# Latent attention and forward recurrence laid between the last input projections, backward recurrence behind them in two sets of tiles

### What is the reference?

```python
def second_block(...):
        h = rms_norm(x, g_mix[l])
        z = h @ w_in[l]
        c_q, c_kv, k_r, hq, hf_f, hf_b, hi, hg = jnp.split(z, IN_SPLITS, axis=-1)
        a = mla(c_q, c_kv, k_r, cos, sin, g_qa[l], g_kva[l], w_qb[l], w_kvb[l], g_qn[l], g_kn[l])
        r = hgrn2(hq, hf_f, hf_b, hi, hg, lower_bounds[l], g_hgo[l])
        x = x + jnp.concatenate([a, r], axis=-1) @ w_o[l]
...
def mla(...):        # 4 heads; 128 + 64 (rotary) columns in q and k, 128 in v
    q = (rms_norm(c_q, g_qa) @ w_qb).reshape(B, S, MLA_HEADS, QK_HEAD)
    kv = (rms_norm(c_kv, g_kva) @ w_kvb).reshape(B, S, MLA_HEADS, QK_NOPE + V_HEAD)
...
    q = rms_norm(q, g_qn)
    k = rms_norm(k, g_kn)
...                  # rotary on the last 64 columns of q and k
    return blocked_attention(q, k, v)      # full softmax, no mask
...
def hgrn2(...):      # k = 1 - f, log f, for each direction; chunks of 64 tokens
    o_f = gla_chunkwise(q, k_f, v, lf_f)
    o_b = gla_chunkwise(q[:, :, ::-1], k_b[:, :, ::-1], v[:, :, ::-1], lf_b[:, :, ::-1])[:, :, ::-1]
    o = rms_norm((o_f + o_b).transpose(0, 2, 1, 3), g_out).reshape(B, S, HG_WIDTH)
    return o * jax.nn.silu(hg)
```

### What was edited?

- The input projections come in the order cq, ckv, kr, v; then all latent projections (queries, rotary parts two heads at a time, keys, values 512 columns wide), whose per-head sums and roots are taken once for all heads; then q, forward gates, backward gates and output gates in tiles of 256 columns.
- The attention goes in 8 units: one query tile (128 rows) of two heads. Each unit's scores, transposes and values stand between 12 groups of three matmuls of the last six projection tiles. Of the forward recurrence's 28 steps, up to 4 stand in each unit.
- The scales of the keys go through a small buffer in DRAM and come back broadcast over partitions, in place of four products with diagonals.
- The residual stream is stored to DRAM before and loaded back before `mix_o`, and the forward recurrence works in its tiles.
- Behind the last projection the backward recurrence runs alone, four heads with a lag of 5 of 12 steps, in two sets of tiles in turn. The attention's half of the first two `mix_o` tiles (16 groups of three matmuls) stands between its steps.

```diff
-        forward = Scan(0, [E[5], E[7], E[10], E[11], E[12], E[17]], B[4], B[5])
-        backward = Scan(1, A[14:16] + Z[0:4], B[6], B[7])
-        for h in range(HG_HEADS):
-            for stage in ("logs", "sums_f", "sums_b", "exps", "operands", "pairs", "states"):
-                rec_steps.append((stage, h))
-            rec_steps.append(("outputs", h))
-        rec_steps += [("tail", HG_HEADS, n) for n in range(7)]
...
-        for r, a in zip_longest(rec_steps, att_steps):
-            MIXER += [s for s in (r, a) if s is not None]
+        forward = Scan(0, X[0:6], B[6], B[7], 0)
+        backward = (Scan(1, A[0:6], B[2], B[3], 1), Scan(1, A[6:12], B[4], B[5], 2))
+        scan_of = lambda way, h: backward[h % 2] if way else forward
+        REC = ("logs", "sums", "exps", "operands", "pairs", "states", "outputs")
+        z_units = [("lin", i, b, k) for i in range(mla_first, mla_last + 1) for b in range(2) for k in range(DT)]
...
+        for u in range(UNITS):
+            MIXER.append(("scores", u))
+            lin(4)
+            if u:
+                MIXER.append(("turn", u - 1, 0))
+            MIXER.append(("exp", u))
+            rec_next()
+            lin(3)
+            if u:
+                MIXER.append(("turn", u - 1, 1))
+            rec_next()
+            lin(3 if u else 1)
+            MIXER.append(("divide", u))
+            if u:
+                MIXER.append(("values", u - 1))
+            rec_next()
+            lin(2 if u else 0)
+            if u:
+                MIXER.append(("out", u - 1))
+            rec_next()
...
+        MIXER += list(rec)
+        mix_units = iter([("mix", c, b, k) for c in range(2) for k in range(MLA_HEADS) for b in range(2)])
+        back = {h: [("rec", stage, 1, h) for stage in REC] + [("fin", n, h) for n in range(1, 6)] for h in range(HG_HEADS)}
+        LAG = 5
+        for n in range(LAG * (HG_HEADS - 1) + len(REC) + 5):
+            for h in range(HG_HEADS):
+                if 0 <= n - LAG * h < len(back[h]):
+                    MIXER.append(back[h][n - LAG * h])
+            if n >= 2:
+                MIXER.extend(u for _, u in zip(range(1), mix_units))
...
+            def z_unit(i, b, k):
+                pos, c = place_of[i] + b, slice(b * P, (b + 1) * P)
+                wh, wl = w_tile(i, False), w_tile(i, True)
...
+                e.matmul(bank_at(pos)[:, :], wh[:, k, c], H_hi[k], start=k == 0, stop=False)
...
+                e.matmul(bank_at(pos)[:, :], wl[:, k, c], H_hi[k], start=False, stop=False)
+                ins = e.matmul(bank_at(pos)[:, :], wh[:, k, c], H_lo[k], start=False, stop=k == DT - 1)
...
+            def mla_scores(u):
+                q = slice(u % TT * P, (u % TT + 1) * P)
...
+                    e.matmul(B[2 + hh][:, :], qn[h][:, q], kn[h], start=True, stop=False)
...
+                    ins = e.matmul(B[2 + hh][:, :], qr[h // 2][r, q], kr[r, :], start=False, stop=True)
...
             def rec_old(sc, h):
+                old = sc.before(h)
                 if sc.fwd:
-                    return [("fwd_moved", h - 1), ("rec_chain", 0, h - 1)] if h else [("kr_rotated",)]
-                return [("rec_added", h - 1), ("rec_scaled", h - 1)] if h else [("centred", 3, DT - 1)]
+                    return [("fwd_moved", old), ("rec_chain", 0, old)] if h else [("keys_moved",), ("mods", len(SEGS) - 1)]
+                if old is None:
+                    return [("mla_lo", UNITS - 1), ("mla_pt", UNITS - 1, 1)] if h else [("mla_max", UNITS - 1)]
+                return [("rec_added", old), ("rec_scaled", old)]
```

More of the change, by code:

```diff
@@ L50, in constant_table @@
     h = ROPE // 2
-    for m in range(h):
+    for m in [r + m for r in (0, ROPE) for m in range(h)]:
         t[m + h, C_ROT + m] = -1
@@ L55, in constant_table @@
     f = (np.float32(10000.0) ** (-np.arange(0, ROPE, 2, dtype=np.float32) / np.float32(ROPE))).astype(np.float32)
-    t[0:h, C_FREQ] = f
-    t[h:ROPE, C_FREQ] = f
+    t[:, C_FREQ] = np.tile(f, P // h)
+    for n in range(2):
+        t[n * ROPE:(n + 1) * ROPE, C_HALF + n] = 1
     half, pair = P // 2, np.zeros((P, PAIR_COLS), np.float32)
@@ new lines, in program, with lin, rec_next @@
+        MIXER, units = [], iter(z_units)
+        def lin(n):
+            MIXER.extend(u for _, u in zip(range(n), units))
+        rec = iter([("rec", stage, 0, h) for h in range(HG_HEADS) for stage in REC])
+        def rec_next():
+            MIXER.extend(u for _, u in zip(range(1), rec))
+        for u in range(UNITS):
[18 more added lines that the diff above has]
+            rec_next()
@@ L552, in sync_program @@
                         *mark(p_landed, "p"))
-                for k in range(ahead + 1):
-                    load_w(i + k)
+                load_w(i + 3)
+                if i == where["z_ff"][0]:
+                    for s in due(seen, ("keys_moved",)):
+                        e.wait_ge(*s)
+                    e.dma_start(key_scales.rearrange("h (i p) -> (h i) p", p=P), diag[0:HT, 0:P]).then_inc(*mark(keys_stored, "keys_stored"))
+                    load_keys(0)
+                if i == where["z_fb"][0]:
+                    load_keys(1)
                 load_mod(FIRST_STEPS + i + 1)
@@ new lines, in mla_values_in @@
+            def mla_values_in(ti):
+                pos, c = place_of[CKV] + TT + ti, slice(ti * P, (ti + 1) * P)
+                wh, wl = (w_tile(CKV, x)[:, :, MLA_HEADS * NOPE:] for x in (False, True))
+                for k in range(2):
+                    for s in due(seen, emptied(pos), ("hi", CKV), ("lo", CKV)):
+                        e.wait_ge(*s)
+                    e.matmul(bank_at(pos)[:, :], lat_hi[2 + k][:, c], wh[:, k, :], start=k == 0, stop=False)
+                    e.matmul(bank_at(pos)[:, :], lat_hi[2 + k][:, c], wl[:, k, :], start=False, stop=False)
+                    ins = e.matmul(bank_at(pos)[:, :], lat_lo[2 + k][:, c], wh[:, k, :], start=False, stop=k == 1)
+                ins.then_inc(*mark(bank_full, "full", pos))
@@ new lines, in mla_norm @@
+            def mla_norm(n):
+                kind, x = PROJ[n]
+                for s in due(seen, ("mla_sq", n), ("normed", 3, DT - 1)):
+                    e.wait_ge(*s)
+                c = {"q": x, "r": 2 * x, "k": MLA_HEADS + x}[kind] * TT
+                for i in range(TT):
+                    sums, picked = (B[6][:, c + i:c + i + TT + 1:TT], cst[:, C_HALF:C_HALF + 2]) if kind == "r" else (B[6][:, c + i:c + i + 1], ones_col)
+                    ins = e.matmul(sums, sq_ring[n % 2][:, i * P:(i + 1) * P], picked, start=n == 0 and i == 0, stop=kind != "q",
+                                   skip_group_check=True)
+                ins.then_inc(*mark(sums_full, "mla_sums", n))
@@ new lines, in tensor_program @@
+            take(CQ)
+            for n in range(6):
+                mla_project(n)
+                if n:
+                    mla_norm(n - 1)
+            marks.table[("used", CQ)] = marks.table[("full", proj_pos(5))]
+            take(CKV)
+            for n in range(6, 10):
+                mla_project(n)
+                mla_norm(n - 1)
+            for ti in range(TT):
+                mla_values_in(ti)
+                if ti == 0:
+                    mla_norm(9)
+            marks.table[("used", CKV)] = marks.table[("full", place_of[CKV] + 2 * TT - 1)]
@@ new lines, in tensor_program @@
+            for step in MIXER:
+                if step[0] == "scores":
+                    mla_scores(step[1])
+                elif step[0] == "turn":
+                    mla_turn(*step[1:])
+                elif step[0] == "values":
+                    mla_values(step[1])
+                elif step[0] == "lin":
+                    z_unit(*step[1:])
+                elif step[0] == "mix":
+                    mix_unit(*step[1:])
+                elif step[0] == "fin":
+                    rec_finish(*step[1:])
+                elif step[0] == "rec":
+                    _, stage, way, h = step
+                    if stage == "pairs":
+                        rec_pairs(scan_of(way, h), h)
+                    elif stage == "states":
+                        rec_states(scan_of(way, h), h)
+                    elif stage == "outputs":
+                        rec_output(scan_of(way, h), h)
@@ new lines, in scalar_program @@
+            for b in range(2):
+                empty(place_of[i] + b, lat[2 + b], ACT.Copy, ("lat", 2 + b))
+            for s in due(seen, ("l_shifted",)):
+                e.wait_ge(*s)
+            e.activation(le0, le0, ACT.Exp).then_inc(*mark(act_curve, "l_exp"))
+            e.activation(le1, le1, ACT.Exp).then_inc(*mark(act_curve, "l_exp"))
+            latent_squares(1)
+            latent_root(0)
+            i = where["z_kr"][0]
+            take(i)
+            empty(place_of[i], kr, ACT.Copy, ("kr",))
@@ new lines, in scalar_program, with value_in @@
+            latent_root(1)
+            latent_split(0)
+            def value_in(j):
+                i = where["z_v"][j]
+                take(i)
```

(170 more changed lines are left out.)

715 lines of the change are left out of this document (253 added, 462 removed).

### What did one profiled run look like?

One profiled execution on the slowest core, in us unless ns is written; L12 is line 12 of the kernel. 1 busy time (PEld: TensorE's weight loads), 2 busy tenths in 40 slices (PEclk: granted clock), 3 DMA queues, 4 the chain that ended last, 5 costly groups with the idle time before them and its releaser, 6 DMA issues. The chain is left out here.

```text
span 2213.5 us, 24090 instructions
## 1 busy us (share of the span) xinstructions
PE 2079.5 (94%) x9916; PEld 1687.0 (76%) x9916; DVE 995.9 (45%) x1360; ACT 680.0 (31%) x917; POOL 353.4 (16%) x279
## 2 busy tenths in 40 slices
PE   4999899999989999899999989998887999999988
PEld 3888788888867877678888877886554788888877
DVE  5656744554463454542222254234665332232343
ACT  2222222122233444232222224343333232223242
POOL 2202410001142010330001031010211110001120
PEclk8999799999999999999999987997887999999999
DMA  8554355655322321122233212220000233232230
GB/s 317 191 197 166 118 184 179 209 202 176 110 82 76 106 95 49 57 77 93 84 122 94 72 60 83 80 84 1 1 1 24 92 118 92 86 114 88 73 106 38
DMA packets 181195, 232.17 MB, mean 105 GB/s; under 512 B 5396, under 2 KB 162830, under 8 KB 181086
## 3 DMA queue, kind: packets, MB, share of 16 engines
q1 hardware_dynamic: 179344, 229.56, 31.4%
q10 hardware_dynamic: 1742, 1.08, 0.2%
HBM read 228.49 MB, written 2.13 MB: 104 GB/s over the span
## 5 line engine op out<-in xcount | busy, mean ns | idle before, releaser
L602 PE MATMUL bank<-operand_hi,w_hi 128*128 128x512 f32 x1592 | 630.1, 396 | 13.8 <-issue 7.8
L605 PE MATMUL bank<-operand_hi,w_lo 128*128 128x512 f32 x1592 | 627.6, 394 | 5.6 <-DVE w_lo L1593 5.6
L608 PE MATMUL bank<-operand_lo,w_hi 128*128 128x512 f32 x1592 | 627.6, 394 | 2.5 <-DVE operand_lo L1664 2.1
L1593 DVE TENSOR_TENSOR w_lo<-w_raw,w_hi 128x2048 fp32r<-128x2048 f32 (+2 forms) x170 | 369.4, 2174 | 574.0 <-ACT w_hi L1129 561.8
L1129 ACT ACTIVATE w_hi<-w_raw 128x2048 fp32r<-128x2048 f32 (+2 forms) x170 | 297.6, 1751 | 275.0 <-PE bank L608 167.3
L602 PEld LDWEIGHTS bank<-operand_hi,w_hi 128*128 128x128 f32 x1592 | 303.7, 191 | 78.9 <-issue 14.2
L605 PEld LDWEIGHTS bank<-operand_hi,w_lo 128*128 128x128 f32 x1592 | 303.8, 191 | 70.7 <-DVE w_lo L1593 7.6
L608 PEld LDWEIGHTS bank<-operand_lo,w_hi 128*128 128x128 f32 x1592 | 303.2, 190 | 71.2 <-DVE operand_lo L1664 5.4
L2261 POOL TENSOR_TENSOR hidden_lo<-scratch,hidden_hi 128x512 fp32r<-128x512 f32 x80 | 102.2, 1299 | 1018.4 <-DVE scratch L1751 809.7
L605 PE MATMUL bank<-hidden_hi,w_lo 128*128 128x512 f32 x656 | 255.9, 390 | 4.7 <-DVE w_lo L1593 4.7
L602 PE MATMUL bank<-hidden_hi,w_hi 128*128 128x512 f32 x656 | 257.6, 393 | 1.0 <-ACT w_hi L1129 1.0
(11 more groups left out here) (332 smaller groups left out, 2143.8 us busy)
## 6 DMA issues: line engine op xcount, KB each, us to landing
mod_raw<-in_w_ada_dram SPq DMA_DIRECT2D x42, 1024.0 KB, 5.6
w_raw<-in_ffn_w_gate_dram SPq DMA_DIRECT2D x22, 1024.0 KB, 5.3
w_raw<-in_ffn_w_up_dram SPq DMA_DIRECT2D x22, 1024.0 KB, 5.3
w_raw<-in_conv_w_in_dram SPq DMA_DIRECT2D x12, 1024.0 KB, 5.3
w_raw<-in_ffn_w_down_dram SPq DMA_DIRECT2D x16, 768.0 KB, 4.4
w_raw<-in_w_in_dram SPq DMA_DIRECT2D x12, 1024.0 KB, 5.4
w_raw<-in_w_gate_dram SPq DMA_DIRECT2D x11, 1024.0 KB, 5.3
w_raw<-in_w_up_dram SPq DMA_DIRECT2D x11, 1024.0 KB, 5.3
```

The costliest lines, as they stand in the source:

```text
L602: e.matmul(bank, wh[:, k, c], hi[k], start=first, stop=False)
L605: e.matmul(bank, wl[:, k, c], hi[k], start=False, stop=False)
L608: ins = e.matmul(bank, wh[:, k, c], lo[k], start=False, stop=stop and last)
L1593: e.tensor_tensor(w_lo[i % 2][:, 0:n], w_raw[i % 3][:, 0:n], w_hi[i % 2][:, 0:n].bitcast(F32), ALU.subtract).then_inc(*mark(lo_cut, "lo", i))
```

### What were the times without the change?

| | |
|---|---|
| median of 3 runs | 2211.28 us (2210.29 to 2215.21) |
| profiled execution, own time | 2215.31 us |
| its span in the trace | 2213.5 us, 24090 instructions |
| PE busy | 2079.5 us (94%) |
| DVE, ACT, POOL busy | 995.9 (45%), 680.0 (31%), 353.4 (16%) us |
| HBM traffic | 232.17 MB, mean 105 GB/s |

### What happened to the run time?

Change in run time: -1.0%.

The changed kernel takes 2189.36 us (median of 4 runs, 2185.54 to 2193.99); the kernel before took 2210.81 us beside it (4 runs, 2210.29 to 2215.21). The ratio is 0.990 with a 95% interval of 0.9872 to 0.9927, so it is faster by 0.7 to 1.3%. The profiled execution took 2185.54 us, span 2183.7 us.

What follows compares the result with a forecast made beforehand. TensorE was taken to bound the kernel nearly everywhere except the second block's mixer. Terms of 22 + 162 + 88 - 11 = 261 us against 285, less a 4 us reserve, gave 20 us less: 2191 us, range 2172 to 2224.

Steps and rivals of the forecast that it cites:

- What bounds the kernel: TensorE nearly everywhere, except the second block's mixer, where 220 us hold only 179.46 us of busy PE at clock 0.79.
- The sum: Changed stages: 22 + 162 + 88 - 11 = 261 us against 285, less a 4 us reserve: 20 us less, 2191 us.
- the latent projections: Standing alone after the change: 84 matmuls, about 20 us, with 2 us of waits.
- the interleaved stretch: Projections, attention and forward recurrence together: 150 us of work filled to some 93%, so 162 us at nearly full clock.
- the tail: Backward recurrence alone, a chain of latencies: 27 steps at a lag of 5 take some 88 us at a low clock.
- six projection tiles and mixer before: In the kernel before, the moved projections (288 matmuls, 65 us) and the mixer (220 us) take 285 us.
- `mix_o` hidden in it: The backward recurrence alone hides 11 us of the output projection.
- reserve for the clock: 4 us taken off the gain for the way back to full clock.
- the forward steps: Forward recurrence in the interleaved stretch: 17 us of its 150 us of work.
- the scores: In the interleaved stretch: 16 query tiles of two products at 1.02 to 1.12 us, 36 us.
- A head's chain: Backward recurrence, one head from scan to gated output without attention in between: an estimated 38 us for 12 steps.
- The way to slower: Three heads' backward steps wait for each other: 5 us each instead of 3.3, tail 45 us longer, 2236 us; slower chance 0.21.

### Why the prediction of 2191 us was right, and where its terms were not

**The main cause is the order.** The kernel before ran projections that kept PE (TensorE's matmuls) full, and then the mixer, attention and recurrence of the second block, which left PE idle for about 42 of 222 us at a mean clock of 0.79. The change lays six tiles of projections and the forward recurrence between the steps of the attention. With the six tiles put ahead of the attention and all else kept as changed, the kernel took 2214.87 us, the same as before (ratio 0.9998, interval 0.9983 to 1.0014); laid between, it takes 2189.36 us (ratio 0.990). The interleaving saves 26.8 us in its stretch (65.3 + 104.5 us apart, 143.0 us together), 17.1 us as PE's idle time and 9.7 us as shorter matmuls, at a clock of 0.98 together where the attention apart had 0.87. The removed work and the part of the output projection `mix_o` that is hidden pay for little more than the backward recurrence left alone: with the tiles apart, the stages from the latent projections to `mix_o` took 356.4 us, against 361.7 us before.

The Trainium skill, page "Perfetto Trace Analysis", section "Optimization Strategy", says that where the most-contended engine changes over time, interleaving such regimes may help beside tuning each. The traces agree: 26.8 us in this stretch.

**What bounds the kernel** was read rightly. The prediction held that TensorE bounds it nearly everywhere and is idle and slow only in the mixer. The two profiled spans differ by 29.8 us, and the stages from the latent projections to `mix_o` differ by 29.9 us.

**The sum** forecast 20 us less. The medians gave 21.5 us, the two traces 29.9 us, so its closeness to the median owes something to the scatter of the runs. Its terms were off in both directions and partly cancelled, which is luck: the latent projections took 7 us more than forecast, the interleaved stretch 19 us less, the tail (the backward recurrence alone) 13 us more.

| term | forecast | measured |
|---|---|---|
| six projection tiles and mixer before | 285 us | 65.3 (timed alone) + 221.9 = 287.2 us |
| latent projections alone | 22 us | 29.0 us |
| other sums and waits between the projections | not named | 6.7 us less |
| interleaved stretch | 162 us | 143.0 us |
| backward recurrence alone | 88 us | 101.0 us |
| `mix_o` hidden in it | 11 us | 9.0 us |
| reserve for the clock | 4 us | in the rows above |

**The latent projections** were put at 84 matmuls in 20 us and 2 us of waits. The 29.0 us had no wait; beside the 84 they hold ten groups of eight small column-sum matmuls, about 0.8 us a group, which the forecast had left out.

**The interleaved stretch** was said to be 150 us of PE work filled to 93%. It was 135.0 us busy with 8.0 us idle, 94%: the filling was right, the work 15 us too high. VectorE and ScalarE were busy 9.1 and 9.2 us in each of the eight units of 17.9 us, less than the 12 us forecast, and PE stayed the limit. The split of PE's work was wrong too. With the forward recurrence run behind the attention, PE was busy 113.7 us in the stretch: the forward steps are 21.3 us of PE's time, not 17, and the attention 48.4 us (113.7 less 65.3), not 68. Most of that miss is the scores, put at 32 products of 1.02 to 1.12 us each, 36 us. Line by line they were busy 15.3 + 9.0 us in the kernel after, against 18.3 + 18.0 us before. Half of the products are the rotary ones, over 64 rows. The kernel before does them one head at a time, the kernel after for two heads one behind the other, on rows 0 to 63 and rows 64 to 127. One rotary product of the kernel before (two records):

```profile
1688.16 1.12 PE L1032 MATMUL bank<-scratch,w_raw 64*128 64x512 f32 x2
```

One unit of the kernel after, its two products over 128 rows and then both rotary ones (four records each):

```profile
1482.23 1.88 PE L1025 MATMUL bank<-scratch,hidden_scratch 128*128 128x512 f32 x4
1484.04 1.13 PE L1030 MATMUL bank<-scratch 64*128 64x512 f32 x4
```

So the two rotary products together took as long as one had, while the two over 128 rows, which also go to two banks, took 1.88 us. The change had removed 9 us of PE's work (18.0 to 9.0 us) that the forecast counted as still there.

**The tail** is the term that failed by its reasoning. The four heads of the backward recurrence follow each other at a lag of 5 steps. A head's chain was put at 38 us for 12 steps and the steps taken as equally long, so a lag of 5 steps gave 16 us a head. The chain was sized well: 39.5 us for head 0 and 32.0 us for head 3 from scan to gated output. But here a head starts at a place in the list of steps, which every engine goes through in order, and not after so many twelfths of a chain. The next head's scan stood right behind this head's last sum on VectorE, which waited for PE's states and outputs, so heads followed each other every 22.2 us. With a lag of 3 in place of 5, and the next scan 11.7 us ahead of that sum, the period was 17.9 us, the tail 86.3 us and the kernel 2173.46 us. Steps of equal length would have made that period 9.5 us (3 of 12 steps of 38 us), so the count of steps fails at this lag too; what sets the 17.9 us was not found. About 6 us more of the tail, in either case, go to a weight tile of `mix_o` that is split into its two parts in the middle of head 0's chain, seen in the timeline and not tried apart: VectorE waits 3.9 us for ScalarE and then works 2.3 us, between two operations of the chain. DVE's timeline of the changed kernel:

```profile
1603.13 0.68 DVE L2154 TENSOR_TENSOR operand_scratch<-operand_scratch 128x512 f32<-128x512 f32 x1
1607.72 2.29 DVE L1679 TENSOR_TENSOR w_lo<-w_raw,w_hi 128x2048 fp32r<-128x2048 f32 x1 [3.91 <-ACT w_hi L1222]
1609.93 0.68 DVE L2161 TENSOR_TENSOR operand_scratch<-operand_scratch 128x512 f32<-128x512 f32 x1
```

The Trainium skill, page "Perfetto Trace Analysis", section "Tensor Engine Instruction (MATMUL, LD_WEIGHTS)", says that the execution FIFO of the tensor engine can reorder a little, and that ACT, DVE and GpSimd are strict FIFO. The timelines agree for VectorE: at lags of 5, 3 and 6 the scan keeps the place that the list of steps gives it, and at a lag of 5 it starts 0.6 us behind the sum.

**The way to slower**, steps of 5 us, a tail of 133 us and a kernel of 2236 us (above the range that was stated), did not come; the tail's 27 steps took 3.7 us on average. **The second set of tiles** was given no term of its own. Rightly at this lag: with one set and a lag of 6 the kernel took 2189.80 us, and the tail 102.2 us.

### What carries over to other kernels?

When a latency-bound phase stands behind a phase that fills the tensor engine, cost the change as busy time plus remaining waits for what is laid together, and separately the part that stays alone: here 143 us against 170 us apart, but 101 us alone at a clock of 0.65. For a software pipeline over in-order engines, look in the list for the operation that the next item's first step stands behind; here the period of 22.2 us was set there and not by the chain divided by the number of steps, and one constant was worth 16 us. A second buffer set pays only with an order that uses it: two sets at a lag of 5 took as long as one at a lag of 6. And where a product fills only 64 rows, see whether another can take the other 64: two rotary products so placed took 1.13 us, one alone 1.12 us.

### What did the runs show of the hardware?

The same instructions ahead of the changed stages took 1401.4 us in the profiled run of the changed kernel and 1410.8 us in that of the kernel with the projections put ahead, and runs of one kernel spread over some 10 us. The granted clock goes with it. Two windows of the changed kernel, then the same two of the other:

```profile
400.00:700.00 300.00, 288.17 (x1301) 236.70 (x1299) 149.63 (x152) 76.67 (x78) 41.04 (x32) 0.98 0.45 150
700.00:1000.00 300.00, 284.92 (x1644) 222.52 (x1645) 150.04 (x324) 126.67 (x255) 68.20 (x59) 0.98 0.23 74
```

```profile
400.00:700.00 300.00, 289.51 (x1291) 237.98 (x1290) 149.62 (x152) 76.28 (x75) 41.10 (x32) 0.96 0.45 149
700.00:1000.00 300.00, 283.49 (x1634) 221.12 (x1634) 149.30 (x324) 127.39 (x254) 68.37 (x59) 0.97 0.23 74
```

The mean clock is 0.96 and 0.97 there instead of 0.98 and 0.98, which by itself is 300 x 0.02 + 300 x 0.01 = 9 us of full clock. What makes the clock fall in one run and not in the other, no run here shows. Stages cut at their own events differ by about 1 us between runs where the code is the same (53.4 and 52.6 us, 101.0 and 99.9 us), so with one profile of each kernel the stages tell more than the spans.
